# The front of a hybrid MLA and pooling block: x scaled at its turning, the shift added behind the projection

### Which function is being tuned?

```python
mod = (c_act @ w_ada[l] + b_ada[l])[:, None, :]
sh1, sc1, gt1, sh2, sc2, gt2 = jnp.split(mod, N_MOD, axis=-1)
h = rmsnorm(x, g_mix[l]) * (1.0 + sc1) + sh1          # (1, 1024, 1024)
proj = h @ w_in[l]                                    # 256 | 128 | 64 | 512 columns
y_mla = mla_mixer(proj[..., :o1], proj[..., o1:o2], proj[..., o2:o3], ...)   # norms the 256 and the 128
y_pool = pool_mixer(proj[..., o3:], ...)              # trailing means of 2, 4, 8, 16 minus u, then w_pool
```

### Which lines change?

`sc1` is now made first, by matmuls with one row of output, in two halves of 512 columns, and x is loaded ahead of it. x is turned four tiles at a time into one PSUM bank for each 128 features; ScalarE scales 512 columns into the high part, and VectorE makes the low part from PSUM in one instruction. GpSimd's copies of the high part fall away. The projection of the first four tiles runs over features 0 to 511 with the first half of the scale, then over the rest. `sh1` is made by VectorE behind that, multiplied with WTM into one row of 448 (`shift_row`), spread to all partitions (`shift_all`) and added to TMO by VectorE; the squares of TMO are taken after that, and the two inverse roots are one of 16 columns. `accumulate(6)`, `wu_lo(2)`, `wu_hi(2)`, the column sums 2 and 3 and the two gates move.

```diff
-            return ADA0[:, j], sc1_in[j], 16
         ring = ADA1 if j < 8 else ADA3
...
-        load_sh1(0)
-        load_ada(0)
+        load_x(0)
+        load_x(1)
...
-        load_sh1(1)
-        load_ada(1)
-        load_sh1(2)
-        load_ada(2)
-        load_sh1(3)
-        load_x(0)
-        load_ada(3)
-        for t in range(1, 4):
-            load_x(t)
-        for i in range(4):
-            sp.dma_start(WTMraw[:, 2 * i:2 * i + 2, :], win_d[:, 2 * i:2 * i + 2, 0:TM]).then_inc(wtm_in[i], 16)
+        load_x(2)
+        load_x(3)
+        load_sc1(0)
+        load_sc1(1)
+        load_wtm(0)
+        load_wtm(1)
+        load_sc1(2)
+        load_sc1(3)
+        load_wtm(2)
+        load_wtm(3)
...
-        sp.wait_ge(S["sh1_rows"], 1)
+        sp.wait_ge(S["sc1_rows"], 1)
         load_wu(0)
         load_wu(1)
+        for j in range(4):
+            load_ada(j)
+
+        sp.wait_ge(S["t1"], 2 * KT)
+        sp.dma_start(WPraw[:], w_pool.rearrange("l g c d -> c (l g) d")).then_inc(S["wp_in"], 16)
         load_ada(4)
         load_ada(5)
 
...
-        for t in range(NT):
-            pool.wait_ge(S["hmod"], t + 1)
-            pool.tensor_scalar(HT[:, HI, :, tok(t)], HTf[:, :, tok(t)], 1.0, 0.0, ALU.mult, ALU.add).then_inc(S["h_hi"], 1)
-
...
+        def rows_out(i):
+            act.wait_ge(S["sc1_rows"], i + 1)
+            act.activation(SCROW[0:1, i], PS[0:1, 4 + 2 * i, :], ACT.Copy).then_inc(S["sc1_out"], 1)
+
+        def scaled_hi(q):
+
+            hf, k = divmod(q, KT)
+            act.wait_ge(S["t1"], q + 1)
+            act.wait_ge(S["modcols"], 1 if k < 4 else 2)
+            act.activation(HT[:, HI, k, half(hf)], PS[:, k % 4, :], ACT.Copy, scale=G1[:, k:k + 1]).then_inc(S["h_hi"], 1)
 
...
-        act.activation(SHROW[0:1], PS[0:1, 4:6, :], ACT.Copy).then_inc(S["sh1_out"], 1)
-        for t in range(1, 4):
+            act.activation(TMO[:, t, 0:TM], PS[:, 4 + t % 4, 0:TM], ACT.Copy).then_inc(S["tm_out"], 1)
+
+        def tm_squares(t):
+
...
-                squares1(t + 4)
-            if t >= 3:
-                tm_out(t - 3)
-        for t in range(NT - 3, NT):
+        rows_out(0)
+        for q in range(4):
+            scaled_hi(q)
+        rows_out(1)
+        for q in range(4, KT):
+            scaled_hi(q)
+        for t in range(4, NT):
+            squares1(t)
+        tm_out(0)
+        tm_out(1)
+        for q in range(KT, KT + 4):
+            scaled_hi(q)
+        tm_out(2)
+        tm_out(3)
+        for q in range(KT + 4, 2 * KT):
+            scaled_hi(q)
+        act.wait_ge(S["ang_ready"], 1)
+        act.activation(SHALF[:], ANG[:], ACT.Sin, scale=0.5)
+        act.activation(SQUART[:], ANG[:], ACT.Sin, scale=0.25).then_inc(S["sin_ready"], 1)
+        for t in range(4, NT):
             tm_out(t)
+        act.wait_ge(S["bias_row"], B["bias_row"] + 1)
+        act.activation(BROW[0:2, 0:TM], PS[0:2, 3, 0:TM], ACT.Copy).then_inc(S["bias_out"], 1)
 
         def u_out(i):
...
         u_out(0)
+        for t in range(NT):
+            tm_squares(t)
         u_out(1)
...
@@ -1311,9 +1332,6 @@
 
             dve.tensor_tensor(out_, full, hi.bitcast(F32), ALU.subtract).then_inc(ready, 1)
...
-        def h_lo(t):
-            dve.wait_ge(S["h_hi"], t + 1)
-            lo(HT[:, LO, :, tok(t)], HTf[:, :, tok(t)], HT[:, HI, :, tok(t)], S["h_ready"])
-
...
+            then(dve.tensor_tensor(MOD[:, c], PS[:, 7, c], COLS[:, c], ALU.add))
+            dve.scalar_tensor_tensor(G1[:, 4 * i:4 * i + 4], MOD[:, c], 1.0, COLS[:, ROW_MIX + 4 * i:ROW_MIX + 4 * i + 4],
+                                     ALU.add, ALU.mult).then_inc(S["modcols"], 1)
+
+        def wtm_lo(i):
...
+        roots1(0)
+        roots1(2)
+        dve.wait_ge(S["rowsT"], 1)
+        dve.tensor_copy(COLS[:], PS[:, 6, 0:N_ROWS]).then_inc(S["cols"], 1)
+        dve.wait_ge(S["cols"], 1)
+        scale_columns(0)
+        scaled_lo(0)
+        wtm_lo(0)
+        scaled_lo(1)
+        scaled_lo(2)
+        wtm_lo(1)
+        scaled_lo(3)
+        scale_columns(1)
+        scaled_lo(4)
+        wtm_lo(2)
+        scaled_lo(5)
+        wtm_lo(3)
+        scaled_lo(6)
+        scaled_lo(7)
+        roots1(4)
+        roots1(6)
+        for q in range(KT, 2 * KT):
+            scaled_lo(q)
 
         def wu_lo(g):
...
+        for j in range(4):
+            accumulate(j)
+        dve.wait_ge(S["colsum"], 2)
+        then(dve.tensor_tensor(MOD[:, 0:8], PS[:, 2, 0:8], COLS[:, 0:8], ALU.add))
+        pair = SHP[:].rearrange("p (k a) -> p k a", a=2)
+        then(dve.tensor_copy(pair[:, :, HI], MOD[:, 0:8]))
+        lo(pair[:, :, LO], MOD[:, 0:8], pair[:, :, HI], S["sh1_ready"])
         wu_lo(1)
...
         dve.wait_ge(S["tm_out"], NT)
-        inverse_root(None, SS[:, 0:8], 8, QR, S["rs1"])
+        dve.wait_ge(S["bias_all"], B["bias_all"] + 1)
+        shift = PS[:, 2, 0:TM].rearrange("p (o n) -> p o n", o=1).broadcast_to([P, 2, TM])
+        for i in range(4):
+            dve.tensor_tensor(TMO[:, 2 * i:2 * i + 2, 0:TM], TMO[:, 2 * i:2 * i + 2, 0:TM], shift, ALU.add).then_inc(S["tm_bias"], 1)
+        accumulate(6)
+        wu_lo(2)
+        dve.wait_ge(S["tm_sq"], B["tm_sq"] + NT)
+        dve.tensor_scalar(VAR[:, 0:8], SS[:, 0:8], 1.0 / QR, EPS, ALU.mult, ALU.add)
+        then(dve.tensor_scalar(VAR[:, 8:16], SS[:, 8:16], 1.0 / LAT, EPS, ALU.mult, ALU.add))
+        inverse_root(None, None, 16, None, S["rs1"])
         dve.wait_ge(S["rs1"], 5)
         dve.wait_ge(S["gq_in"], 16)
         dve.wait_ge(S["gkv_in"], 16)
         for t in range(NT):
             ins = dve.scalar_tensor_tensor(TMO[:, t, 0:QR], TMO[:, t, 0:QR], RS[:, t:t + 1], GQ[:], ALU.mult, ALU.mult)
-        then(ins)
-        inverse_root(None, SS[:, 8:16], 8, LAT, S["rs1"])
-        dve.wait_ge(S["rs1"], 6)
         for t in range(NT):
-            dve.scalar_tensor_tensor(TMO[:, t, QR:QR + LAT], TMO[:, t, QR:QR + LAT], RS[:, t:t + 1], GKV[:],
+            dve.scalar_tensor_tensor(TMO[:, t, QR:QR + LAT], TMO[:, t, QR:QR + LAT], RS[:, 8 + t:9 + t], GKV[:],
                                      ALU.mult, ALU.mult).then_inc(S["tm_norm"], 1)
...
+        def turn_x1(hf, k0, tiles):
+
+            for t in tiles:
+                pe.wait_ge(S["xn1"], t + 1)
+                for k in range(k0, k0 + 4):
+                    q = KT * hf + k
+                    if q >= 4 and t == 4 * hf:
+                        pe.wait_ge(S["h_ready"], q - 3)
+                    ins = pe.transpose(PS[:, k % 4, (t % 4) * P:(t % 4 + 1) * P], X[:, t, k * P:(k + 1) * P], IDENT[:])
+                    if t == 4 * hf + 3:
+                        ins.then_inc(S["t1"], 1)
+
+        def project(t, k0, k1):
+            if k0 == 0 and t >= 4:
+                pe.wait_ge(S["tm_out"], t - 3)
+            if k0 == 0 and t == 2:
+                pe.wait_ge(S["sc1_out"], 2)
+            if k0 == 0 and t == 3:
+                pe.wait_ge(S["modcols"], 2)
+            for k in range(k0, k1):
+                pe.wait_ge(S["h_ready"], KT * (t // 4) + k + 1)
+                if k % 2 == 0:
                     pe.wait_ge(S["wtm_ready"], k // 2 + 1)
                 for p, (a, b) in enumerate(PASSES):
-                    ins = pe.matmul(PS[:, 4 + t % 2, 0:TM], HT[:, a, k, tok(t)], WTM[:, b, k, :],
-                                    start=(k == 0 and p == 0), stop=(k == KT - 1 and p == 2))
-            ins.then_inc(S["tm_done"], 1)
-
-        def pool_group(i):
+                    ins = pe.matmul(PS[:, 4 + t % 4, 0:TM], HT[:, a, k, tok(t)], WTM[:, b, k, :],
+                                    start=(k == 0 and p == 0), stop=(k == KT - 1 and p == 2), skip_group_check=True)
+            if k1 == KT:
+                ins.then_inc(S["tm_done"], 1)
+
+        turn_x1(0, 0, (0, 1))
+        scale_rows(0, 0)
+        turn_x1(0, 0, (2, 3))
+        scale_rows(0, 1)
+        scale_turn(0)
+        scale_rows(1, 0)
+        project(0, 0, 4)
+        scale_rows(1, 1)
+        project(1, 0, 4)
+        scale_turn(1)
+        project(2, 0, 4)
+        turn_x1(0, 4, range(4))
+        project(3, 0, 4)
+        project(0, 4, KT)
+        project(1, 4, KT)
+        turn_x1(1, 0, range(4, NT))
+        project(2, 4, KT)
+        project(3, 4, KT)
+        turn_x1(1, 4, range(4, NT))
+        for t in range(4, NT):
+            project(t, 0, KT)
+            if t == 6:
+                col_sum(0)
+        col_sum(1)
+
+        def shift_row():
+            pe.wait_ge(S["sh1_ready"], B["sh1_ready"] + 1)
+            for a in (HI, LO):
+                for k in range(KT):
+                    ins = pe.matmul(PS[0:2, 3, 0:TM], SHP[:, 2 * k:2 * k + 2], WTM[:, a, k, :],
+                                    start=(a == HI and k == 0), stop=(a == LO and k == KT - 1))
+            ins.then_inc(S["bias_row"], 1)
+
+        def shift_all():
+            pe.wait_ge(S["bias_out"], B["bias_out"] + 1)
```

(164 more changed lines are left out.)

6 lines of the change are left out of this document (removed).

### What does the profiler show before the change?

The page is one execution under the profiler, slowest core; times in us unless marked ns, Lnnn a source line. Parts: engine busy times, 40 slices in busy tenths (PEclk is TensorE's granted clock), DMA queues, the critical chain, the costliest instruction groups (busy, mean ns, idle before and its releaser), DMA issues.

```text
span 1048.0 us, 12647 instructions
## 1 busy us (share of the span) xinstructions
PE 993.6 (95%) x4605; PEld 816.2 (78%) x4605; DVE 679.0 (65%) x957; ACT 446.7 (43%) x759; POOL 409.5 (39%) x306
## 2 busy tenths in 40 slices
PE   5799989999999999989999999999999997999995
PEld 1598777787888878778888888888888886788884
DVE  5848865677523789955844854764676646847867
ACT  1662246877611566533333233233235223734442
POOL 1313676599512130063644545454461200037510
PEclk9699999999999999989999999999999998999998
DMA  9903110544032243265355455534639749855513
GB/s 330 351 1 104 38 41 1 191 131 152 11 110 92 81 141 101 96 194 181 116 166 181 144 168 152 172 139 151 205 117 322 272 169 377 321 191 175 200 66 155
DMA packets 119929, 165.20 MB, mean 158 GB/s; under 512 B 8694, under 2 KB 61754, under 8 KB 119868
## 3 DMA queue, kind: packets, MB, share of 16 engines
q1 hardware_dynamic: 119868, 164.40, 46.8%
HBM read 124.26 MB, written 40.11 MB: 157 GB/s over the span
## 4 chain that ended last, share of the span: by engine, by line
PE 75%; DVE 11%; DMA 3%; ACT 3%; POOL 3%; issue 3%; SPq 2%; POOLq 0%; DVEq 0%; ACTq 0%
PE PS L2137 39%; PE PS L2171 14%; PE PS L1841 13%; PE PS L1900 4%; PE PS L2015 3%; DVE GT L1300 1%; DMA ADA<-in_w_ada 1%; DMA REraw<-in_w_down 1%; POOL WIN L713 1%; DMA REraw<-t_scratch 1%; PE PS L2027 1%; DVE RS L1276 1%; POOL ropeQ L730 1%; ACT PR L985 1%; PE PS L2087 1%
## 5 line engine op out<-in xcount | busy, mean ns | idle before, releaser
L2171 PE MATMUL PS<-RE 128*128 128x512 f32 x924 | 212.9, 393 | 7.1 <-DVE RE L1312 6.1
L2171 PEld LDWEIGHTS PS<-RE 128*128 128x128 f32 x924 | 174.9, 189 | 44.7 <-DVE RE L1312 6.5
L1312 DVE TENSOR_TENSOR RE<-REraw,RE 128x1024 fp32r<-128x1024 f32 x77 | 105.8, 1413 | 81.5 <-ACT RE L1148 80.3
L2137 PE MATMUL PS<-HT,WS 128*128 128x512 f32 x528 | 126.0, 395 | 4.6 <-ACT U L1131 4.6
L1148 ACT ACTIVATE RE<-REraw 128x1024 fp32r<-128x1024 f32 x77 | 80.7, 1061 | 112.4 <-DMA REraw<-in_w_down 59.4
L2137 PE MATMUL PS<-HB,WS 128*128 128x512 f32 x528 | 123.3, 389 | 0.0
L2137 PEld LDWEIGHTS PS<-HT,WS 128*128 128x128 f32 x528 | 101.0, 191 | 26.2 <-issue 5.0
L2137 PEld LDWEIGHTS PS<-HB,WS 128*128 128x128 f32 x528 | 99.2, 188 | 20.5
L2137 PE MATMUL PS<-HT,W 128*128 128x512 f32 x480 | 112.0, 393 | 0.0
L2137 PEld LDWEIGHTS PS<-HT,W 128*128 128x128 f32 x480 | 91.0, 190 | 18.9
L1691 DVE TENSOR_TENSOR SG<-PS,PV 128x512 f32<-128x512 f32 x22 | 15.0, 684 | 106.8 <-PE PS L2137 106.8
(11 more groups left out here) (261 smaller groups left out, 1871.5 us busy)
## 6 DMA issues: line engine op xcount, KB each, us to landing
REraw<-h_scratch SPq DMA_DIRECT2D x77, 256.0 KB, 4.8
h_scratch<-SG SPq DMA_DIRECT2D x55, 256.0 KB, 2.4
ADA<-in_w_ada SPq DMA_DIRECT2D x12, 1024.0 KB, 8.3
TW<-in_w_down SPq DMA_DIRECT2D x22, 512.0 KB, 4.5
t_scratch<-TW SPq DMA_DIRECT2D x44, 256.0 KB, 5.0
REraw<-t_scratch SPq DMA_DIRECT2D x44, 256.0 KB, 6.0
REraw<-in_w_down SPq DMA_DIRECT2D x33, 256.0 KB, 5.8
X<-in_x SPq DMA_DIRECT2D x16, 512.0 KB, 9.4
```

The source lines that it names most:

```text
L1312: dve.tensor_tensor(out_, full, hi.bitcast(F32), ALU.subtract).then_inc(ready, 1)
L2137: ins = pe.matmul(PS[:, bank, :], l, r, start=fresh and z == 0, stop=z == len(terms) - 1, skip_group_check=not fresh)
L2171: ins = pe.matmul(PS[:, D_BASE[p] + j, :], RE[e][:, a, 0, tok(j)], RE[e][:, b, 1, :], start=p in (1, 2, 7) and i == 0 and x_ == 0, stop=i ...
```

### What were the times without the change?

| what | us |
|---|---|
| median of three runs (lowest, highest) | 1046.86 (1044.49, 1049.01) |
| the profiled execution: its own time | 1049.83 |
| the profiled execution: its span | 1048.0 |
| TensorE busy in the span | 993.6 (95%) |
| VectorE, ScalarE, GpSimd busy | 679.0, 446.7, 409.5 |
| TensorE busy, 0 to 20 / 20 to 40 / 40 to 60 | 9.60 / 14.94 / 16.14 |
| TensorE busy, 60 to 80 / 80 to 100 / 100 to 120 | 20.00 / 20.00 / 20.00 |
| TensorE busy, 120 to 140 / 140 to 160 | 18.36 / 16.29 |
| granted TensorE clock, share of full, 20 to 40 / 40 to 60 | 0.78 / 0.71 |

### What was predicted before the run?

TensorE was taken as nearly always busy from the first projection matmul to about 126 us, then VectorE and GpSimd set the front's pace. Projection gain against later norms, sums and closing: 4 us later at the handover, 1050.5 us; range 1036 to 1059.

### What happened to the run time?

New time over old: 1.0169, so slower.

The changed kernel takes 1065.43 us (1062.98 to 1067.18) against 1046.36 us of the kernel before on the same chip: a ratio of 1.0169, with a 95% interval of 1.0146 to 1.0191. That is 15 to 20 us slower, 17.7 us at the middle of the interval; the two medians, each of four runs, lie 19.1 us apart. The profiled execution spans 1065.0 us against 1048.0.

A forecast was written before the change was run, and what follows sets the result against it.

The forecast's parts named there:

- The early start: First projection matmul, at 45.83 us before, would start near 30, some 15 us earlier, needing only four x tiles and half the scale.
- The projection would end at 88 to 91 us: End of the projection on TensorE, 92.03 us before; part of the earlier start survives, a gain of 1 to 4 us.
- the wait for the second half of x: In the projection, TensorE stands about 5 us while VectorE norms that half behind eight low parts of the first.
- second cold start: Between the projections on TensorE; with the second scale rows and the column sums, some 6 us more.
- The added work: Shift work behind the scaled tiles: sixteen multiply-adds, 12.5 us on VectorE, and sixteen matmuls of 448 columns, 3.4 on TensorE.
- The norms: TMO's norms, finished at 110.0 us before, wait for shift row, four adds and squares; estimated 118 to 125 us.
- GpSimd's wait of 5.51 us: GpSimd's former wait for VectorE at its trailing sums comes back, against sums beginning some 8 to 12 us later.
- The closing's lateness: First group's closing slips from 130.68 to about 135 us, pooling products and rotations with it; handover to attention 4 us later.
- The rival of the forecast: Early start holds, second half of x in time: projection ends near 80, norms at old time, 1038 us; faster had 0.27.

### Why the prediction had the direction right and the size wrong

The forecast was 4 us slower, 1050.5 us, with a range up to 1059; the kernel came out 17.7 us slower, at 1065.4. The main cause of the loss is that the shift is made on VectorE behind the scaled tiles and that the norms of the projection's output wait for it. Without the additions and the wait the changed kernel took 1056.6 us; without the rest of the work on the shift as well (and with the latents turned in their old place) 1050.7 us; with the old place of the moved column sums and gates besides, 1047.3 us, the time of the kernel before. Some 9 us are the wait and what stood with it ahead of the norms, some 7 us the work on the shift, some 3 us the moved sums; the last of these is the least certain, as the intervals of its two runs overlap. With nothing left out, spreading the row right behind its making and splitting the third weight behind the norms gave back 3.2 us; what the additions, the four multiply-adds and the squares cost ahead of the norms was not measured one by one.

**The early start, expected at 30 us, worth 15.** Too high. The first projection matmul started at 37.8 us, 8.0 us earlier. VectorE's angles for the rotation kept the first root until 15.9 us and TensorE's first transposes until 20.6, and only behind these did the scale rows come. The first eight of them took 5.55 us, the second eight, the same work, 3.59; the first ones came just behind 13.3 us in which TensorE idled, though the granted clock reads 1.00 there too.

**The projection would end at 88 to 91 us, a gain of 1 to 4.** Missed by 3 to 6 us, and the gain did not come: 93.9 against 92.0 before. From the first projection matmul to the end it took 56.0 us against 46.2. Of the 9.8 us more, 4.5 went into three waits for VectorE (1.34, 0.79 and 2.38 us; only the last is the wait for the second half of x, forecast at about 5), 3.59 and 1.05 into the second scale rows and their turning, and 0.95 into a column sum. The "second cold start" of the forecast did not come in this profile: the granted clock was 1.00 (the level of 2.4 GHz) from 20 to 80 us, where the kernel before has 0.78 from 20 to 40 and 0.71 from 40 to 60. It is no sure thing either way: in the profile of the kernel without the additions, whose list is the same up to there, the clock was 0.91 from 60 to 80 us, and the tile behind the wait of 2.38 us took 6.67 us instead of 5.10.

**The added work, 12.5 us on VectorE and 3.4 on TensorE.** The durations held: the sixteen multiply-adds took 11.9 us and the 16 matmuls of the shift row 3.47. How much of this work would lie on the path was not said in the forecast. The run without the work shows what it costs once the wait is gone: the last norm moves from 117.6 to 109.1 us, and the kernel takes 7.2 us less.

**The norms, estimated for 118 to 125 us instead of 110.0.** This is the step that failed, together with the next: they ended at 130.7, 20.7 us late where the forecast had 8 to 15, of which it handed on only 8 to 12 to the trailing sums. The forecast had the right chain but put a size on it without the places its parts have in each engine's list. On TensorE the spreading of the row stands behind 48 matmuls of the first pooling group, so the additions start at 110.1 us, when the norms of the kernel before are done. On VectorE the additions (4.08 us), four multiply-adds (5.02) and the third weight's split (1.64) follow ahead of the roots; the last two were not in the sum at all. Against that, some time comes back behind the roots' start: from there to the last norm it takes 10.0 us (120.7 to 130.7) against 15.1 before (94.9 to 110.0). The second root, which is gone, had taken 2.4 us; the first had taken 6.4 us beside GpSimd's rotation of the keys, where the one root of 16 columns takes 4.7.

**GpSimd's wait of 5.51 us would come back.** It did not: 4.31 us of it stayed, so 1.2 came back. The closing of the first group stands behind three splits of weights and four multiply-adds in VectorE's list, and these hang on the same late stretch: the first of the splits waits 2.83 us for GpSimd. GpSimd's sums were done at 145.4 us, and VectorE came to the closing at 148.4. So the closing slipped by 17.7 us, to 148.4, and not to about 135.

**The closing's lateness reaches the end.** This held: 17.7 us late at the first closing, 19.3 at the first score, of which 1.9 are the column sums moved ahead of the query products, and 17.0 at the end of the span.

The rival of the forecast, an early start that holds and ends near 1038 us, needed a projection that ends near 80 us and the norms at their old time. The first was never reached: even with all work on the first shift left out and the old place of the sums, the projection ended at 92.7 us. There the norms ended at 108.0 us, 2 us earlier than before, and the kernel was still not faster: the first closing starts at 129.3 us against 130.7. GpSimd's sums were done at 126.3 us there, and VectorE came to the closing 3 us later. So the norms alone do not set the handover; VectorE's list behind them has a part in it.

### What carries over to other kernels?

An operand that comes late is costly where a reduction waits for the sum. Moving the shift behind the product took it off the start, which gained 8.0 us there and nothing by the end of the projection, and put it in front of two norms, which stood ahead of GpSimd's trailing sums. In kernels whose engines run fixed lists, price a dependent chain by walking each engine's list up to the instruction, with all that stands ahead of it, and not by the sum of the chain's own durations; here what stood ahead was 48 matmuls of 512 columns and 6.7 us of VectorE work. The Trainium skill, in "Perfetto Trace Analysis", section "Optimization Strategy", advises to find the gaps on the engine that matters, see what they wait for and make that start sooner; here the gaps of 4.21 and 6.95 us on TensorE name it, both ended by VectorE. The run in which the additions started 5.4 us sooner, with no gain in time that can be told, shows that a second gate can stand right behind the first: there VectorE waited 3.13 us for a weight's split instead.

### What did the runs show of the hardware?

VectorE's instructions with two operands in SBUF took up to about four times as long beside GpSimd's sums. The same 128x512 weight split took 0.69 us in the kernel before, just when GpSimd's sums were over, and 2.87 us in the changed one, where GpSimd was making trailing sums. The first row is of the kernel before, the others of the changed one:

```profile
126.33 0.69 DVE L1312 TENSOR_TENSOR WP<-WPraw,WP 128x512 fp32r<-128x512 f32 x1
```

```profile
138.91 5.22 POOL L719 TENSOR_TENSOR WIN<-WIN 128x1024 f32<-128x1024 f32 x2
...
141.81 2.87 DVE L1333 TENSOR_TENSOR WP<-WPraw,WP 128x512 fp32r<-128x512 f32 x1
144.60 0.70 DVE L1333 TENSOR_TENSOR WUV<-WUVraw,WUV 128x512 fp32r<-128x512 f32 x1
```

Four multiply-adds took 3.12 us with GpSimd idle (in the kernel whose shift row is spread at once), 5.02 beside its rotation of the keys (in the changed kernel) and 7.14 beside its sums (in the kernel without the additions). The Trainium skill, in "SBUF — State Buffer", section "Who interferes with whom", says that a VectorE instruction with two SBUF inputs contends with a GpSimd instruction that reads SBUF, and calls their shared pair of ports an exclusive lock; the rows agree, as the split of 2.87 us ends 0.55 us behind the end of GpSimd's second sum (144.13 us). So the place of such work relative to GpSimd's is part of its price: 2 to 4 us for each group of four multiply-adds here.

The granted clock was lower in the stretches with the new waits. The windows of the changed kernel give, for 20 us each, the busy time of TensorE, its weight loads, VectorE, ScalarE and GpSimd (with instructions), then the granted clock, the DMA share and GB/s:

```profile
100.00:120.00 20.00, 20.00 (x88) 14.41 (x86) 14.17 (x18) 8.64 (x36) 5.85 (x7) 1.00 0.43 144
120.00:140.00 20.00, 15.79 (x68) 13.18 (x67) 15.58 (x40) 3.72 (x10) 12.35 (x10) 0.83 0.10 27
140.00:160.00 20.00, 13.88 (x71) 11.25 (x69) 14.65 (x18) 5.75 (x13) 13.70 (x11) 0.90 0.16 53
160.00:180.00 20.00, 17.54 (x81) 14.12 (x82) 11.76 (x10) 12.72 (x23) 15.00 (x18) 0.84 0.00 1
```

In the kernel before the clock is 1.00 (the level of 2.4 GHz) in all four stretches; a mean below that holds time at the level of 1.2 GHz. Behind the wait of 4.21 us sixteen transposes took 3.67 us instead of 1.91. Not every wait was followed by this: in the kernel that spreads the shift row at once and splits the third weight behind the norms, the same transposes took 1.97 us behind a wait of 3.25 us, and the clock was 1.00 from 120 to 140 us. How much of the 17.7 us is owed to the clock was not measured; in the run without the addition, where TensorE meets the latents without a wait, the clock is 1.00 from 100 to 140 us.
